# Expert sums of a mixture-of-experts step held with tokens on the partitions instead of channels

## The chip, the cores and the metric

The program runs on one core of a Trainium2 chip. The metric is the device time of one execution in microseconds (us). Engines are named as in the profile: PE (TensorE, with PEld for its weight loads), DVE (VectorE), ACT (ScalarE), POOL (GpSimd) and SP (SyncE, which here issues the weight transfers).

## The reference, cut to what matters

The program is one inference step of two layers over 264 tokens (256 of a prompt, 8 single-token samples) with 1024 channels. Each layer has a mixer and then a mixture of experts. Everything is float32.

```python
def moe(h, ...):                      # x: 264 x 1024
    scores = sigmoid(x @ w_router)    # 64 experts, top 8 of a token are kept
    combine[token, expert] = wts      # weights of the 8, zero elsewhere
    for each expert e:
        hw = silu(x @ w_gate[e]) * (x @ w_up[e]) * combine[:, e]
        routed = routed + hw @ w_down[e]
    shared = (silu(x @ ws_gate) * (x @ ws_up)) @ ws_down
    return routed + shared
...
f = moe(h, ...)
x = x + g2 * rmsnorm(f, ng[3])
```

## The kernel before, in words

Activations lie transposed, with channels on the partitions: `xT`, `hT` and the expert sums `yacc` are 128 x 8 x 264, where partition p and tile c stand for channel 8p + c. The experts are taken in 32 pairs per layer, with 64 slots for each expert of a pair, 128 slots in all (more rounds follow only if an expert has over 64 tokens; with these inputs there is one round per layer, so 64 pair turns in the program).

Order of the work is written out by hand, engine by engine, with counting semaphores. In a pair turn (the loop body of `moe` in the PE block, four turns unrolled as `b`):

- `choose` on DVE (L1710) builds the one-hot selector `slotsel` (88 tokens x 3 x 128 slots) from the ranks `posm`. `slots()` on PE transposes it in three pieces of 88 tokens into PSUM bank 4, and ACT's `slot_tokens` copies it to `selT` (slots x 264 tokens). `take_slots` on DVE (L1715, L1718) turns `selT` into token numbers, and POOL gathers those token rows by an indirect DMA (L610) into `xg`, two pairs ahead. A row in `h_rows` holds the 1024 channels and behind them the 64 expert weights of the token (`HROW` = 1088), which POOL writes in two DMAs (L595, L600).
- `take_weights` on DVE (L1723, L1724) copies the two weight columns of the pair from `xg` to `wt`.
- PE: gate product, `slots()`, up product, then the put-back of the pair before: eight matmuls of `gout[:, c::DT]` (stationary, 128 slots x 128 channels, every eighth channel) with `selT` (moving, 264 tokens) into three PSUM banks in turn. DVE adds each of them to `yacc` (`add_back`, L1729). Then PE transposes the hidden rows `ghid` (written by DVE at L1752, with `wt` as a factor) and the next pair's gathered rows (`rows_in`), and runs the down product in 512-column pieces. DVE and ACT copy its two halves to `gout` (L1756).
- SP reloads the ring of 12 one-megabyte slots as PE reports a unit used (`unit_used`).

All PE matmuls stand at one helper's line (L651), its transposes at L654, all ACT activations at L1181. In the trace a float32 matmul appears as two records.

Before the pairs, the shared expert's down product (`shd_mm`) fills `yacc`: eight tiles of two matmuls with strided stationary weights, copied by ACT. After them, `post(3)` or `post(7)` does the end norm: eight squares on DVE (L1388), `sum_squares` with a matrix of ones on PE, a square root on ACT (`root`), a reciprocal (L1381) and a wide product (L1417) on DVE, then eight updates of `xT` (L1422), each of which raises `y_done`. In layer 0 `pre(4)` follows tile by tile (ACT squares, `sum_squares(4)`); in layer 1 six transposed pieces are copied out by ACT and stored.

Of the kernel before, what the change touches and what calls it, by code (L numbers as in the profile page):

```python
# [21 lines left out]
P = 128  # L22
# [44 lines left out]
HROW = D + NE  # L67
# [3 lines left out]
CB_R = DT * (NPAIR + 1)  # L71
# [93 lines left out]
def build(nc, ins, outs):  # L165
# [13 lines left out]
    with ExitStack() as ctx:  # L179
# [96 lines left out]
        ACT_NORMS, DVE_NORMS = (2, 4, 6), (0, 1, 3, 5, 7)  # L276
# [20 lines left out]
        yacc = me.take(DT, T)  # L297
        xg = [me.take(HROW) for _ in range(2)]
        xgT = me.take(DT, P)
        slotsel = me.take(3, 2, CAP)  # L300
        selT = [me.take(T) for _ in range(4)]
        wt = me.take(4)
# [6 lines left out]
        comb = me.take(3, NE)  # L309
# [11 lines left out]
        mx.at = DT * T  # L321
# [36 lines left out]
        signals("round_set", "sel", "slot_tr", "selT_sb", "idx", "gather_go", "comb_ready", "gat_a", "gat_b", "xt_mm", "xt_sb", "wt_set", "gsil", "ghid",  # L358
# [3 lines left out]
        h_rows = [nc.dram_tensor(f"h_rows{l}", (T, HROW), F32).ap() for l in range(2)]  # L362
# [5 lines left out]
        def back_bank(c):  # L368

            return 5 + (c + 1) % 3  # L370
# [55 lines left out]
        def _(sp):  # L426
# [7 lines left out]
            def wait_used(n):  # L434
# [6 lines left out]
                elif kind == "gmi":  # L441
                    sp.wait_ge(S["z_mm1"], 2 * (n - U_GMI + 1))
                elif kind in ("abo", "gmo"):
                    sp.wait_ge(S["out_mm"], 8 * (l + 1))
                elif kind in ("shg", "shu"):
                    sp.wait_ge(S["sh_mm"], 2 * l + (1 if kind == "shg" else 2))
                else:
                    sp.wait_ge(S["shd_mm"], 8 * (l + 1))
# [75 lines left out]
        def _(pool):  # L524
# [3 lines left out]
            for name in ("ht_sb", "gsil", "ghid", "os_a", "os_b", "cb_add", "unit_used", "wt_set"):  # L528
                pool.sem_inc(S[name], ONE)
# [62 lines left out]
            def moe(l):  # L592

                pool.wait_ge(S["htr_sb"], 6 * l + 6)
                pool.dma_start(h_rows[l][:, 0:D].rearrange("(t p) d -> p t d", p=TR), htok[0:TR]).then_inc(S["htok_out"], 16)  # L595
# [3 lines left out]
                with nc.allow_non_contiguous_dma(reason="the weights of a token behind its row"):  # L599
                    pool.dma_start(h_rows[l][:, D:HROW].rearrange("(t p) e -> p t e", p=TR), comb[0:TR]).then_inc(S["htok_out"], 16)  # L600
                pool.wait_ge(S["htok_out"], 32 * (l + 1))
# [18 lines left out]
                with pool.Fori(first, end) as r:  # L620
                    with pool.Fori(0, NTURN) as i:
                        for b in range(EBODY):
                            pool.wait_ge(S["xt_mm"], r * XT_R + i * 8 + (2 * b + 2))
                            pool.wait_ge(S["wt_set"], r * NPAIR + i * EBODY + (b + 1) + ONE)
# [24 lines left out]
        def _(pe):  # L649
# [9 lines left out]
            def sum_squares(k):  # L659

                for c in range(DT):
                    if k in ACT_NORMS:
                        pe.wait_ge(S["sq_act"], DT * ACT_NORMS.index(k) + c + 1)
                    else:
                        pe.wait_ge(S["sq_ready"], DT * DVE_NORMS.index(k) + c + 1)
# [295 lines left out]
            def moe(l):  # L961
# [38 lines left out]
                def slots():  # L1000

                    for t in range(3):
                        last = tr(psum[:, 4, t * TR:(t + 1) * TR], slotsel[0:TR, t].rearrange("p a s -> p (a s)"))
# [13 lines left out]
                for m in range(DT):  # L1017
                    if m >= 2:
                        pe.wait_ge(S["shd_sb"], 8 * l + m - 1)
# [3 lines left out]
                    if m == 2:  # L1023
                        first_slots(first, 1)
                pe.wait_ge(S["shd_sb"], 8 * l + 8)
# [9 lines left out]
                with pe.Fori(first, end) as r:  # L1035
# [4 lines left out]
                    with pe.Fori(0, NTURN) as i:  # L1040
                        for b in range(EBODY):
# [29 lines left out]
                            for c in range(DT):  # L1071
                                pe.wait_ge(S["cb_add"], r * CB_R + i * 32 + (8 * b + max(c - 2, 0)) + ONE)
                                mm(psum[:, back_bank(c), 0:T], gout[:, c::DT], selT[(b + 3) % 4]).then_inc(S["cb_mm"], 1)
# [8 lines left out]
                            rows_in(xg[nb], r * CB_R + i * 32 + (8 * b + 6) + ONE)  # L1082
# [14 lines left out]
                    for c in range(DT):  # L1097
                        pe.wait_ge(S["cb_add"], r * CB_R + (DT * NPAIR + max(c - 2, 0)) + ONE)
                        mm(psum[:, back_bank(c), 0:T], gout[:, c::DT], selT[3]).then_inc(S["cb_mm"], 1)
                    pe.wait_ge(S["xt_sb"], (r + 1) * XT_R)  # L1100
                    with pe.If(r + 1 < end):
                        first_slots(r + 1, 0)
                        first_slots(r + 1, 1)

# [5 lines left out]
            sum_squares(3)  # L1110
# [55 lines left out]
            sum_squares(7)  # L1166

            for n in range(6):
# [4 lines left out]
                for c in range(4):  # L1173
                    last = tr(psum[0:TR, n % 2, c * P:(c + 1) * P], xT[:, half * 4 + c, t * TR:(t + 1) * TR])
# [4 lines left out]
        def _(act):  # L1179
# [93 lines left out]
            def moe(l):  # L1273
# [16 lines left out]
                def slot_tokens(jj):  # L1290
                    f(selT[jj], psum[:, 4, 0:T], ACT.Copy).then_inc(S["selT_sb"], 1)
# [3 lines left out]
                for m in range(DT):  # L1295
                    act.wait_ge(S["shd_mm"], 8 * l + m + 1)
                    f(yacc[:, m, :], psum[:, 2 + m % 2, 0:T], ACT.Copy).then_inc(S["shd_sb"], 1)
                    if m == 2:
# [8 lines left out]
                with act.Fori(first, end) as r:  # L1307
# [22 lines left out]
            outputs(0, yacc)  # L1330
# [3 lines left out]
            root(3)  # L1334
# [20 lines left out]
            root(7)  # L1355
            for n in range(6):
# [3 lines left out]
                f(out, psum[0:TR, n % 2, :].rearrange("p (c d) -> p c d", c=4), ACT.Copy).then_inc(S["fin_sb"], 1)  # L1360
# [3 lines left out]
        def _(dve):  # L1364
# [49 lines left out]
            def post(k, l, half, y, tile_ready=None):  # L1414
# [8 lines left out]
                dve.wait_ge(S["y_done"], DT * (2 * l + half + 1))  # L1423

# [223 lines left out]
            def moe(l):  # L1648
# [35 lines left out]
                V.tensor_tensor(comb[0:TR], g3(score), over(csum[0:TR], NE), ALU.mult).then_inc(S["comb_ready"], 1)  # L1684
# [21 lines left out]
                def choose(j2):  # L1706

                    iota = K[0:TR, C_IOTA:C_IOTA + CAP].unsqueeze(1).unsqueeze(1).broadcast_to([TR, 3, 2, CAP])
                    p = posm[0:TR, :, bass.ds(j2, 2)] if not isinstance(j2, int) else posm[0:TR, :, j2:j2 + 2]
                    V.tensor_tensor(slotsel[0:TR], iota, over(p, CAP), ALU.is_equal).then_inc(S["sel"], 1)  # L1710

                def take_slots(jj, count):

                    dve.wait_ge(S["selT_sb"], count)
                    V.tensor_tensor_reduce(sel_tok, selT[jj], K[:, C_IOTA:C_IOTA + T], 1.0, float(NO_ROW),  # L1715
# [118 lines left out]
```

## Time and profile before

| what | value |
|---|---|
| time, median of 3 runs | 1687.82 us (1683.09 to 1688.51) |
| profiled execution | 1685.53 us |
| its span, first to last instruction | 1683.8 us |
| PE busy | 1523.9 us (91%) |
| DVE busy | 633.3 us (38%) |
| ACT busy | 288.4 us (17%) |
| mean granted PE clock | 0.957 |

The span is what the trace covers; the profiled execution's own time is 1.73 us longer. A busy time is the union of an engine's records. A row of the timeline has start, length, engine, line, operation and the count of merged records; in brackets stands the idle time ahead of it and what ended it.

### The profile page before, as it was taken

The numbers are of one execution on the slowest core, as the hardware profiler recorded it, in microseconds if no ns is written. First come the engines' busy times: TensorE is split into PE (matmuls) and PEld (weight loads), VectorE is DVE, ScalarE is ACT, GpSimd is POOL, SyncE is SP. The second block draws the span as 40 slices with busy tenths as digits, with TensorE's granted clock in tenths as the row PEclk, the third lists the DMA queues.
The fourth block names the chain that finished last, engine by engine and source line by source line (L and its number), as shares of the span: only waits on it lengthen the run. The fifth ranks groups of instructions, "written<-read, shape, count | busy, mean of one in ns | idle before, by whom it ended". The sixth has DMA issues, their size and how long they took to land.

```text
span 1683.8 us, 28927 instructions
## 1 busy us (share of the span) xinstructions
PE 1523.9 (91%) x10866; PEld 1076.2 (64%) x10866; DVE 633.3 (38%) x1550; ACT 288.4 (17%) x589; POOL 180.2 (11%) x183
## 2 busy tenths in 40 slices
PE   5989882769999999999999699699999999999993
PEld 2657571657666666666666588576666666666662
DVE  2037653353333333333333432533333333333333
ACT  0012100031111111111112211311111111111111
POOL 0000499000000000000000000000000000000000
PEclk9999995879999999999999899799999999999996
DMA  9976840526999999999993831259999999999931
GB/s 378 358 289 262 323 153 7 198 110 228 407 396 414 409 409 400 400 402 398 408 401 137 337 124 53 109 212 397 397 410 403 408 406 405 404 407 406 393 150 26
DMA packets 80388, 519.19 MB, mean 308 GB/s; under 512 B 14290, under 2 KB 14498, under 8 KB 20176
## 3 DMA queue, kind: packets, MB, share of 16 engines
q1 hardware_dynamic: 68192, 494.07, 73.2%
q0 software_dynamic: 12144, 24.38, 4.3%
q8 instruction: 38, 0.62, 0.1%
q14 instruction: 14, 0.11, 0.0%
HBM read 533.10 MB, written 4.81 MB: 319 GB/s over the span
## 4 chain that ended last, share of the span: by engine, by line
PE 85%; POOL 6%; DVE 3%; DMA 3%; issue 1%; ACT 1%; SPq 0%; ACTq 0%; DVEq 0%; POOLq 0%
PE psum L651 78%; PE psum L654 7%; POOL arena L567 2%; DMA ring<-in_w_mod 1%; DMA ring<-in_ab_w_in 1%; DVE rstd L1381 1%; ACT arena L1181 1%; POOL arena L579 1%; POOL ring L578 1%; DVE arena L1417 1%; POOL arena L572 1%; POOL ring L576 1%; POOL ring L574 1%; POOL arena L575 0%; POOL arena L577 0%
## 5 line engine op out<-in xcount | busy, mean ns | idle before, releaser
L651 PE MATMUL psum<-ring,arena 128*64 128x256 f32 (+2 forms) x5552 | 704.9, 409 | 7.5 <-issue 5.2
L651 PEld LDWEIGHTS psum<-ring,arena 128*64 128x64 f32 (+1 forms) x5552 | 368.3, 137 | 297.7 <-issue 161.8
L1181 ACT ACTIVATE arena<-psum 128x512 f32<-128x512 f32 (+4 forms) x471 | 218.3, 498 | 1088.4 <-PE psum L651 553.2
L651 PE MATMUL psum<-arena 128*128 128x264 f32 (+2 forms) x2096 | 319.2, 322 | 7.5 <-DVE arena L1756 2.0
L651 PEld LDWEIGHTS psum<-arena 128*128 128x128 f32 (+1 forms) x2096 | 296.5, 238 | 40.3 <-issue 34.2
L1729 DVE TENSOR_TENSOR arena<-arena,psum 128x264 f32<-128x264 f32 x528 | 225.5, 430 | 44.9 <-PE psum L651 24.1
L651 PE MATMUL psum<-hT,ring 128*128 128x264 f32 x928 | 219.7, 396 | 21.0 <-DVE hT L1402 11.5
L651 PEld LDWEIGHTS psum<-hT,ring 128*128 128x128 f32 x928 | 179.4, 196 | 62.8 <-issue 17.9
L610 POOL DMA_INDIRECT arena<-h_rows,slot_idx x68 | 67.8, 996 | 995.2 <-DVE slot_idx L1718 995.2
L654 PE MATMUL psum<-K,arena 128*128 128x128 f32 (+4 forms) x962 | 125.8, 270 | 32.9 <-DMA arena<-out_scratch 30.0
L654 PEld LDWEIGHTS psum<-K,arena 128*128 128x128 f32 (+4 forms) x962 | 109.2, 146 | 65.0 <-DMA arena<-out_scratch 30.4
L1756 DVE COPY arena<-psum 128x512 f32<-128x512 f32 x64 | 44.3, 692 | 274.5 <-PE psum L651 274.5
L1715 DVE CUSTOM_DVE_ANT_0 arena<-arena,K 128x264 f32<-128x264 f32 x68 | 29.5, 433 | 196.1 <-ACT arena L1181 196.1
L1752 DVE SCALAR_TENSOR_TENSOR arena<-arena,psum 128x256 f32<-128x256 f32 x64 | 30.7, 480 | 163.8 <-PE psum L651 163.8
L651 PE MATMUL psum<-ring 128*32 128x512 f32 (+1 forms) x448 | 52.9, 570 | 18.8 <-DMA ring<-in_w_mod 15.3
L651 PE MATMUL psum<-arena,ring 64*64 64x64 f32 (+1 forms) x448 | 56.1, 302 | 9.4 <-DVE hT L1604 7.5
L651 PEld LDWEIGHTS psum<-arena,ring 64*64 64x64 f32 (+1 forms) x448 | 49.3, 184 | 15.1 <-DVE hT L1604 7.7
L651 PE MATMUL psum<-hT,K 128*128 128x264 f32 x120 | 37.7, 480 | 22.1 <-ACT hT L1181 18.7
L651 PEld LDWEIGHTS psum<-hT,K 128*128 128x128 f32 x120 | 28.4, 243 | 31.8 <-ACT hT L1181 20.0
L651 PEld LDWEIGHTS psum<-ring 128*32 128x32 f32 (+1 forms) x448 | 13.1, 117 | 44.3 <-issue 33.1
L1710 DVE TENSOR_TENSOR arena<-K,arena 88x384 f32<-88x384 f32 x68 | 37.1, 545 | 11.5 <-ACT arena L1181 9.2
L1181 ACT ACTIVATE ring<-psum 128x264 f32<-128x264 f32 (+2 forms) x21 | 10.2, 501 | 102.0 <-PE psum L651 95.8
(185 smaller groups left out, 563.0 us busy)
## 6 DMA issues: line engine op xcount, KB each, us to landing
ring<-in_moe_w_gate SPq DMA_DIRECT2D x128, 1024.0 KB, 9.2
ring<-in_moe_w_up SPq DMA_DIRECT2D x128, 1024.0 KB, 10.6
ring<-in_moe_w_down SPq DMA_DIRECT2D x128, 1024.0 KB
ring<-in_w_mod SPq DMA_DIRECT2D x48, 1024.0 KB, 8.4
ring<-in_ab_w_in SPq DMA_DIRECT2D x13, 1024.0 KB, 8.1
ring<-in_gm_w_in SPq DMA_DIRECT2D x8, 1024.0 KB, 6.1
ring<-in_ab_w_out SPq DMA_DIRECT2D x4, 1024.0 KB, 6.4
ring<-in_gm_w_out SPq DMA_DIRECT2D x4, 1024.0 KB, 4.8
```

What stands on the lines that cost most here:

```text
L567: step(nc.gpsimd.tensor_tensor(t[:, :, 0:n], t[:, :, 0:n], t[:, :, n:2 * n], ALU.add))
L572: step(nc.gpsimd.tensor_tensor(t, Sp, rows(kk_v, i0), ALU.mult))
L574: step(nc.gpsimd.tensor_tensor(Sp, Sp, rows(w_v, i0), ALU.mult))
L610: pool.indirect_dma_start(xg[jj % 2], None, h_rows[l], bass.IndirectOffsetOnAxis(slot_idx[:, jj:jj + 1], 0), bounds_check=T - 1, oob_is_er ...
L651: return nc.tensor.matmul(out, lhsT, rhs, start=start, stop=stop)
L654: return nc.tensor.transpose(out, in_, ident[0:in_.shape[0], 0:in_.shape[0]])
L1181: return nc.scalar.activation(out, in_, func, **kw)
L1710: V.tensor_tensor(slotsel[0:TR], iota, over(p, CAP), ALU.is_equal).then_inc(S["sel"], 1)
L1715: V.tensor_tensor_reduce(sel_tok, selT[jj], K[:, C_IOTA:C_IOTA + T], 1.0, float(NO_ROW), ALU.mult, ALU.add, idxf[:, jj:jj + 1]).then_inc(S ...
L1729: V.tensor_tensor(yacc[:, c, :], yacc[:, c, :], psum[:, back_bank(c), 0:T], ALU.add).then_inc(S["cb_add"], 1)
L1752: V.scalar_tensor_tensor(ghid, gsil, wt[:, b:b + 1], psum[:, 1, 0:DE], ALU.mult, ALU.mult).then_inc(S["ghid"], 1)
L1756: V.tensor_copy(gout[:, 512:D], psum[:, 3, :]).then_inc(S["os_b"], 1)
```

## The change

The sums `yacc` are held with tokens on the partitions: 88 tokens x 3 x 1024 channels. A put-back is six matmuls of `selT` (stationary, 128 slots x 88 tokens) with `gout` (moving, 512 contiguous channels), and `add_back` is six additions of 88x512. The shared expert's down product has six pieces of the same shape. The weight of a slot is computed by six one-column matmuls in `slots()`, the selector times the pair's columns of `comb` (copied to `cpair` by `choose`), into column 264 of PSUM bank 4; ACT copies it along with the selector. So `take_weights`, `wt`, the weight columns of `h_rows` and their DMA are gone. The end norm is done on token rows: one row sum of squares on DVE, two on ACT, a small square root and reciprocal, and three 88x88 diagonal matrices of the factors; 24 matmuls (`scaled_tiles`, stationary `yacc[0:TR, t, c::DT]`, moving the diagonal) scale and transpose back, and DVE adds each tile to `xT` from PSUM. `sum_squares(3)` and `sum_squares(7)` are gone.

```diff
-HROW = D + NE
+NBACK = 6
-        def back_bank(c):
-            return 5 + (c + 1) % 3
+        def back_part(c):
+            return c // 2, slice(c % 2 * 512, c % 2 * 512 + 512), 5 + c % 3
...
                 pool.wait_ge(S["htr_sb"], 6 * l + 6)
-                pool.dma_start(h_rows[l][:, 0:D]...)
+                pool.dma_start(h_rows[l]...)
...
-                pool.wait_ge(S["comb_ready"], l + 1)
-                    pool.dma_start(h_rows[l][:, D:HROW]..., comb[0:TR])
-                            pool.wait_ge(S["wt_set"], ...)
...
                 def slots():
                     for t in range(3):
-                        last = tr(psum[:, 4, t * TR:(t + 1) * TR], slotsel[0:TR, t]...)
+                        tr(psum[:, 4, t * TR:(t + 1) * TR], slotsel[0:TR, t]...)
+                    for t in range(3):
+                        for e in range(2):
+                            last = mm(psum[64 * e:64 * e + 64, 4, T:T + 1], slotsel[0:TR, t, e, :], cpair[0:TR, t, e:e + 1], t == 0, t == 2)
...
-                for m in range(DT):
+                for c in range(NBACK):
...
-                        last = mm(psum[:, 2 + m % 2, 0:T], mix_view(u0 + 2)[:, j, m::DT], shid[:, j, :], j == 0, j == 1)
+                        last = mm(psum[0:TR, 2 + c % 2, :], shid[:, j, t * TR:(t + 1) * TR], mix_view(u0 + 2)[:, j, cols], j == 0, j == 1)
...
-                            for c in range(DT):
-                                pe.wait_ge(S["cb_add"], r * CB_R + i * 32 + (8 * b + max(c - 2, 0)) + ONE)
-                                mm(psum[:, back_bank(c), 0:T], gout[:, c::DT], selT[(b + 3) % 4])
+                            for c in range(NBACK):
+                                t, cols, bank = back_part(c)
+                                pe.wait_ge(S["cb_add"], ... + (NBACK * b + max(c - 2, 0)) + ONE)
+                                mm(psum[0:TR, bank, :], selT[(b + 3) % 4][:, t * TR:(t + 1) * TR], gout[:, cols])
...
+            def scaled_tiles(l):
+                pe.wait_ge(S["diag_set"], l + 1)
+                for c in range(DT):
+                    for t in range(3):
+                        last = mm(psum[:, c % 7, t * TR:(t + 1) * TR], yacc[0:TR, t, c::DT], y_diag[0:TR, t, :])
+                    last.then_inc(S["yt_mm"], 1)
...
-            sum_squares(3)
+            scaled_tiles(0)
...
+                act.wait_ge(S["next"], end)
+                for t in (1, 2):
+                    last = f(htok[0:TR, t], yacc[0:TR, t], ACT.Square, scale=D ** -0.5, accum_out=y_ms[0:TR, t:t + 1])
+                f(y_ms[0:TR], y_ms[0:TR], ACT.Sqrt, bias=eps[0:TR, 0:1])
...
+            def add_experts(l):
+                V.tensor_tensor_reduce(htok[0:TR, 0], yacc[0:TR, 0], yacc[0:TR, 0], 1.0 / D, 0.0, ALU.mult, ALU.add, y_ms[0:TR, 0:1])
+                v(V.reciprocal(y_ms[0:TR], y_ms[0:TR]))
+                for t in range(3):
+                    last = V.tensor_scalar(y_diag[0:TR, t], ident[0:TR, 0:TR], y_ms[0:TR, t:t + 1], None, ALU.mult)
+                for c in range(DT):
+                    V.tensor_tensor(y_samp[:, c], y[:, NPR:T], g[:, c, 1:NSEQ], ALU.mult)
+                    V.scalar_tensor_tensor(xT[:, c, 0:NPR], y[:, 0:NPR], g[:, c, 0:1], xT[:, c, 0:NPR], ALU.mult, ALU.add)
+                    V.tensor_tensor(xT[:, c, NPR:T], xT[:, c, NPR:T], y_samp[:, c], ALU.add)
...
                 def choose(j2):
+                    V.tensor_copy(cpair[0:TR], comb[0:TR, :, cols])
                     V.tensor_tensor(slotsel[0:TR], iota, over(p, CAP), ALU.is_equal)
...
-                def take_weights(b, j2, count):
-                    V.tensor_copy(wt[0:64, b:b + 1], xg[b % 2][0:64, bass.ds(j2 + D, 1)])
-                    V.tensor_copy(wt[64:128, b:b + 1], xg[b % 2][64:128, bass.ds(j2 + (D + 1), 1)])
...
-                        V.tensor_tensor(yacc[:, c, :], yacc[:, c, :], psum[:, back_bank(c), 0:T], ALU.add)
+                        V.tensor_tensor(yacc[0:TR, t, cols], yacc[0:TR, t, cols], psum[0:TR, bank, :], ALU.add)
...
-            post(3, 0, 1, yacc)
+            add_experts(0)
...
-            post(7, 1, 1, yacc)
+            add_experts(1)
```

## Rows read from the trace of the kernel before

**Rows 1.** Busy time by stage: length, five engines with records, granted clock, DMA share, GB/s.

```profile
402.00:923.00 521.00, 520.85 (x3488) 348.44 (x3488) 185.98 (x508) 86.02 (x191) 31.74 (x32) 1.00 0.94 380
1118.00:1640.80 522.80, 522.69 (x3488) 349.49 (x3488) 185.98 (x509) 86.06 (x192) 31.74 (x32) 1.00 0.94 379
```

**Rows 2.** Timeline of PE over one pair turn of layer 0.

```profile
568.49 0.45 PE L654 MATMUL psum<-K,arena 88*128 88x88 f32 x3
568.86 3.67 PE L651 MATMUL psum<-ring,arena 128*64 128x256 f32 x32
572.47 4.22 PE L651 MATMUL psum<-arena 128*128 128x264 f32 x16
576.52 1.26 PE L654 MATMUL psum<-K,arena 128*128 128x128 f32 x10
577.72 7.11 PE L651 MATMUL psum<-ring,arena 128*64 128x512 f32 x48
584.76 0.45 PE L654 MATMUL psum<-K,arena 88*128 88x88 f32 x3
```

**Rows 3.** Groups by line and form, whole span: busy us, mean ns of one, idle before.

```profile
L651 PE MATMUL psum<-ring,arena 128*64 128x512 f32 x1024 | 233.8, 598 | 0.0
L651 PE MATMUL psum<-hT,ring 128*128 128x264 f32 x928 | 219.7, 396 | 21.0 <-DVE hT L1402 11.5 <-DMA ring<-in_ab_w_in 5.7 <-DVE hT L1646 3.8
L651 PE MATMUL psum<-ring 128*32 128x512 f32 x384 | 49.1, 625 | 18.8 <-DMA ring<-in_w_mod 15.3 <-issue 3.5
L651 PE MATMUL psum<-arena 64*64 64x64 f32 x1008 | 36.5, 223 | 5.4 <-DVE arena L1563 1.9 <-issue 1.5 <-DVE arena L1593 1.5
L651 PE MATMUL psum<-arena,K 88*88 88x64 f32 x36 | 3.1, 241 | 0.0
```

**Rows 4.** The same view, DVE and ACT.

```profile
L1567 DVE TENSOR_TENSOR arena<-arena,psum 128x512 f32<-128x512 f32 x10 | 6.9, 688 | 16.2 <-PE psum L651 16.2
L1752 DVE SCALAR_TENSOR_TENSOR arena<-arena,psum 128x256 f32<-128x256 f32 x64 | 30.7, 480 | 163.8 <-PE psum L651 163.8
L1723 DVE COPY arena<-arena 64x1 f32 x64 | 8.9, 139 | 1.3 <-PE psum L654 1.3
L1181 ACT ACTIVATE arena<-arena 128x1056 f32<-128x1056 f32 x3 | 3.1, 1077 | 0.0
```

**Rows 5.** Waits in total: engine and line, releaser, us, times, longest.

```profile
POOL arena L610 <- DVE slot_idx L1718: 995.2, 68, 15.4
DVE arena L1756 <- PE psum L651: 274.5, 64, 4.3
```

**Rows 6.** Timeline of PE from the shared expert's down product to the pairs, layer 0.

```profile
390.78 3.21 PE L651 MATMUL psum<-arena,ring 128*128 128x264 f32 x12 [0.68 <-issue]
393.83 0.39 PE L654 MATMUL psum<-K,arena 88*128 88x88 f32 x3
394.06 5.08 PE L651 MATMUL psum<-arena,ring 128*128 128x264 f32 x20
399.90 1.09 PE L654 MATMUL psum<-K,arena 128*128 128x128 f32 x8 [0.77 <-ACT arena L1181]
```

**Rows 7.** Timeline of the end of layer 0's experts.

```profile
924.15 4.22 PE L651 MATMUL psum<-arena 128*128 128x264 f32 x16 [1.01 <-DVE arena L1756]
929.85 3.83 PE L651 MATMUL psum<-hT,K 128*128 128x264 f32 x16 [1.48 <-DVE hT L1388]
939.91 6.00 PE L651 MATMUL psum<-hT,K 128*128 128x264 f32 x16 [6.24 <-ACT hT L1181]
945.95 0.48 ACT L1181 ACTIVATE rstd<-psum,eps 128x264 f32<-128x264 f32 x1 [3.32 <-PE psum L651]
```

**Rows 8.** Busy time by stage (columns as in rows 1), after layer 0's experts.

```profile
934.00:939.90 5.90, 0.00 (x0) 0.00 (x0) 5.50 (x7) 0.66 (x3) 0.00 (x0) 0.80 1.01 425
```

**Rows 9.** Timeline of the end of layer 1: last put-backs, last copy to the output.

```profile
1641.71 4.22 PE L651 MATMUL psum<-arena 128*128 128x264 f32 x16 [1.01 <-DVE arena L1756]
1663.98 2.00 ACT L1181 ACTIVATE arena<-psum 88x512 f32<-88x512 f32 x2 [0.30 <-PE psum L654]
```

More of the change, by code:

```diff
@@ L296, in build @@
         me = Arena(arena, 17600)
-        yacc = me.take(DT, T)
-        xg = [me.take(HROW) for _ in range(2)]
+        y0 = arena[:, 0:DT * T].rearrange("p (c t) -> p c t", c=DT)
+        yacc = me.take(3, D)
+        xg = [me.take(D) for _ in range(2)]
         xgT = me.take(DT, P)
         slotsel = me.take(3, 2, CAP)
-        selT = [me.take(T) for _ in range(4)]
-        wt = me.take(4)
+        selT = [me.take(T + 1) for _ in range(4)]
+        cpair = me.take(3, 2)
         idxf = me.take(4)
@@ L308, in build @@
         posm = me.take(3, NE + 4)
-        comb = me.take(3, NE)
+        comb = me.take(3, NE + 4)
+        y_ms, y_diag, y_samp = me.take(3), me.take(3, TR), me.take(DT, NSA)
         htok = me.take(3, D)
@@ L361, in build @@
         eload = [sem(f"eload{i}") for i in range(ESLOTS)]
-        h_rows = [nc.dram_tensor(f"h_rows{l}", (T, HROW), F32).ap() for l in range(2)]
+        h_rows = [nc.dram_tensor(f"h_rows{l}", (T, D), F32).ap() for l in range(2)]
         nrounds = ctx.enter_context(nc.sbuf_tensor("nrounds", [P, 2], mybir.dt.int32))
@@ L594, in moe @@
                 pool.wait_ge(S["htr_sb"], 6 * l + 6)
-                pool.dma_start(h_rows[l][:, 0:D].rearrange("(t p) d -> p t d", p=TR), htok[0:TR]).then_inc(S["htok_out"], 16)
+                pool.dma_start(h_rows[l].rearrange("(t p) d -> p t d", p=TR), htok[0:TR]).then_inc(S["htok_out"], 16)
                 for j in range(2):
                     step(nc.gpsimd.memset(xg[j], 0.0))
-                pool.wait_ge(S["comb_ready"], l + 1)
-                with nc.allow_non_contiguous_dma(reason="the weights of a token behind its row"):
-                    pool.dma_start(h_rows[l][:, D:HROW].rearrange("(t p) e -> p t e", p=TR), comb[0:TR]).then_inc(S["htok_out"], 16)
-                pool.wait_ge(S["htok_out"], 32 * (l + 1))
+                pool.wait_ge(S["htok_out"], 16 * (l + 1))
                 pool.wait_ge(S["round_set"], l + 1)
@@ L1165, in _ @@
             moe(1)
-            sum_squares(7)
+            scaled_tiles(1)
             for n in range(6):
@@ L1173, in _ @@
                 for c in range(4):
-                    last = tr(psum[0:TR, n % 2, c * P:(c + 1) * P], xT[:, half * 4 + c, t * TR:(t + 1) * TR])
+                    last = tr(psum[0:TR, 1 + n % 2, c * P:(c + 1) * P], xT[:, half * 4 + c, t * TR:(t + 1) * TR])
                 last.then_inc(S["fin_tr"], 1)
@@ L1290, in slot_tokens @@
                 def slot_tokens(jj):
-                    f(selT[jj], psum[:, 4, 0:T], ACT.Copy).then_inc(S["selT_sb"], 1)
+                    f(selT[jj], psum[:, 4, 0:T + 1], ACT.Copy).then_inc(S["selT_sb"], 1)
                 act.wait_ge(S["slot_tr"], first * SEL_R + 1)
                 slot_tokens(0)
[L1295 to L1298, printed above, removed]
+                for c in range(NBACK):
+                    t, cols, _ = back_part(c)
+                    act.wait_ge(S["shd_mm"], NBACK * l + c + 1)
+                    f(yacc[0:TR, t, cols], psum[0:TR, 2 + c % 2, :], ACT.Copy).then_inc(S["shd_sb"], 1)
+                    if c == 1:
                         act.wait_ge(S["slot_tr"], first * SEL_R + 2)
@@ L1328, in moe @@
                             slot_tokens(j)
-            outputs(0, yacc)
+                act.wait_ge(S["next"], end)
+                for t in (1, 2):
+                    last = f(htok[0:TR, t], yacc[0:TR, t], ACT.Square, scale=D ** -0.5, accum_out=y_ms[0:TR, t:t + 1])
+                last.then_inc(S["ss_mm"], 1)
+                act.wait_ge(S["ss_mm"], 4 * l + 4)
+                act.wait_ge(S["sq_ready"], SQ_FROM[4 * l + 3] + 1)
+                f(y_ms[0:TR], y_ms[0:TR], ACT.Sqrt, bias=eps[0:TR, 0:1]).then_inc(S["sd_ready"], 1)
+            outputs(0, y0)
             root(1)
@@ L1333, in _ @@
             moe(0)
-            root(3)
             pre(4)
@@ L1354, in _ @@
             moe(1)
-            root(7)
             for n in range(6):
@@ L1718, in take_slots, with add_back @@
                     V.tensor_copy(slot_idx[:, jj:jj + 1], idxf[:, jj:jj + 1]).then_inc(S["idx"], 1)
[L1720 to L1727 removed]
+                def add_back(base):
+                    for c in range(NBACK):
+                        t, cols, bank = back_part(c)
                         dve.wait_ge(S["cb_mm"], base + (c + 1))
[L1729 removed]
+                        V.tensor_tensor(yacc[0:TR, t, cols], yacc[0:TR, t, cols], psum[0:TR, bank, :], ALU.add).then_inc(S["cb_add"], 1)
                 choose(0)
```

84 lines of the change are left out of this document (48 added, 36 removed).

## The prediction, made before the changed kernel was run

> **What bounds the kernel now.** I read the busy time by stage first [rows 1]. The two pair loops take 521.0 and 522.8 us of the 1683.8 us span, 62%, and in both PE is busy all the time, at full granted clock (1.00). DVE is busy for 186 us of each. DMA is also near its limit (share 0.94), so the next question is which of the two sets the pace. The timeline of PE over one turn answers it [rows 2]: the records follow each other without a gap and the turn lasts 584.76 - 568.49 = 16.27 us. The wait list says the same from the other side: in all 64 turns DVE stands idle for up to 4.3 us until PE has finished the down product, and POOL's gather waits on DVE's indices (995.2 us), not on a transfer [rows 5]. So in the loop every ns added to PE's stream comes out 64 times, and work taken off DVE, POOL or DMA comes out nowhere.
>
> One turn on PE [rows 2]: three selector transposes 568.86 - 568.49 = 0.37 us, the up product 3.61, the put-backs 576.52 - 572.47 = 4.05, ten transposes 1.20, then down and the next gate product together 7.04, of which the gate product is another 3.61 and the down product 3.43.
>
> **What a matmul record costs.** Half the forecast hangs on this. A float32 matmul is two records. The put-back's sixteen records (128 stationary columns, 264 moving) take 4.05/16 = 253 ns each. The same shape with contiguous stationary columns takes 219.7/928 = 237 ns [rows 3], partly in slower-clock stages. The down product's 512-column records run two at a time, on two 64-column halves of the array: 3.43/8 = 429 ns per couple. The modulation's run four at a time, on 32-column strips: 49.1/96 = 511 ns per foursome [rows 3]. A foursome costs nearly what a couple costs, so they do run side by side, and one 512-column record by itself needs 427 ns or so, 0.835 ns a moving column, however few stationary columns it has. 264 x 0.835 = 220 ns, which leaves 17 ns on a contiguous record and 33 on a strided one.
>
> **The change, part by part.**
>
> *Put-backs (PE, on the path).* Six matmuls of 512 columns are 12 records: 12 x 0.428 = 5.13 us, against 4.05: **+1.08 us a turn**. The columns that stream rise from 8 x 264 = 2112 to 6 x 512 = 3072, because only 88 of 128 stationary columns are filled; the 16 x 33 ns that strided loads and starts cost today (0.53 us) is all there is to win. Lower bound: no overhead at all, 1.07. Upper: 17 ns left on each record, 1.28.
>
> *Slot weights (PE, on the path).* Six one-column matmuls, 12 records, stationary 88x64. No row shows such a record, so its weight load must be bounded. From below: four-at-a-time 64x64 records, 36.5/1008 = 36 ns. From above: the 88-token transposes with 128 stationary columns, 0.37/3 = 124 ns. Nearest is the 88x88 record at 3.1/36 = 86 ns [rows 3]; scaled to 64 columns it is 63 ns. 12 x 63 = **+0.75 us a turn** (0.43 to 1.49).
>
> *DVE.* Two copies of 0.14 go, one of about 0.15 comes (`cpair`), ahead of the selector; six additions at 0.69 (the 128x512 row) replace eight [rows 4]. Cover: DVE idles up to 4.3 us a turn before L1756. PE's put-back c waits for addition c - 3 (three banks): a put-back lasts 0.86 us, an addition 0.69, behind the 0.48 us of L1752, so DVE keeps up. Nothing; if an addition took over 0.86, PE would wait for the excess.
>
> *ACT.* One more column in a selector copy: nothing. The selector arrives 0.75 us later, and with it indices and gather, but the gather is a whole turn ahead of its use.
>
> *POOL and DMA.* The weight write and 256 bytes a row go. The gather waits for indices, not for the rows [rows 5]; nothing.
>
> *Shared down product (twice).* Today 390.78 to 399.14 with one selector in it [rows 6]. Then 24 records x 0.428 = 10.27 plus the transposes 0.37, and 0.75 twice for two selectors: end at 390.78 + 0.75 + 10.27 + 0.37 + 0.75 = 402.9, plus a larger last copy (0.2): **+4.0 us a layer**.
>
> *End of layer 0.* Today: put-backs start at 924.15, the second `sum_squares` ends at 945.9 [rows 7]. Then: put-backs end at 929.3. The additions, resets and the step to the squares take 1.3 (today 1.48 up to the first square's use [rows 7]); 930.6. ACT's two squares are 2.2 (1077 ns for 1056 elements [rows 4]); square root, reciprocal and three diagonals, five small dependent steps, an estimated 1.3: 934.1. `scaled_tiles` is 48 records of 88 moving columns with strided stationary columns. Bounds: 124 ns (contiguous load, the transposes of rows 2) and 253 ns (the strided put-back). I take 253, the one strided row: 12.1 us. PE has by then idled 4.8 us; in a like idle stretch of today the mean granted clock was 0.80 [rows 8], that is part of it at 1.2 instead of 2.4 GHz, and the `sum_squares` behind it took 6.00 us where the one at full clock took 3.83 [rows 7]. I add the same 2.2: 948.4. `sum_squares(4)` follows, 3.8 us as in the full-clock case [rows 7]: 952.2. **+6.3 us** (-1 to +16: all loads at 124 ns, or all of it at half clock).
>
> The strided loads are where a rule bears. The strided put-back record is 16 ns dearer than the contiguous one, little enough that its load may be nearly hidden under 264 moving columns; under 88 it is not. The Trainium skill's page "SBUF — State Buffer", section "Door 1: The DMA port swizzle", says that accesses which each cross into a new 16-byte line lose bandwidth. By that rule the 32-byte step of `yacc[0:TR, t, c::DT]` is slow, which is the 253 ns end; without it the tiles would take 6 us and the end of the layer would be about even.
>
> *End of layer 1.* The same to the end of `scaled_tiles`: 1641.71 + 24.25 = 1665.96. Then half a microsecond of transposes and six copies of 1.0 us, as today [rows 9]: 1672.6 against 1665.98, **+6.6 us**.
>
> **Sum.** 64 x (1.08 + 0.75) = 117.1, plus 8.0, 6.3 and 6.6: 138 us. On the profiled execution (1685.53 us; span 1683.8) that is 1823.5, rounded to **1824 us**. The median of the runs is 2.3 us above that execution. Changes under 0.3%, about 5 us, can't be told from none here.
>
> **Rivals.**
>
> *The put-backs go by records, not by columns (faster).* Place: PE's put-backs. If a lone 512-column record cost what the down product's do on the average (214 ns) or what today's put-back record costs (253 ns), 12 records would be 2.6 to 3.0 us. A turn would change by -1.48 to -1.01, plus 0.75, so 64 turns by -47 to -17 us; the shared product and the layer ends, shorter by the same records, come to +6 to +8 together: 1644 to 1677. It decides from about 0.26 us a record downwards. For it: the mean per record in the down product. Against it: the foursome of 32-column strips at 511 ns, which shows that those records overlap, and the step from the products' 256-column records (113 ns) to the 512-column ones (214 ns), a factor of 1.9. The Trainium skill's page "TensorE: Matmul & The Clock Gate", section "Back-to-back issue gap", has a rule of this kind: load-and-multiply pairs in a stream at about 81 ns for 128 columns and 131 ns for 512, so four times the columns for 1.6 times the time. By that rule the change would come out on this rival's side; the trace's factor of 1.9 for two times the columns speaks against it. Chance 0.04.
>
> *The one-column matmuls don't overlap (slower still).* If a small load can't start under the matmul ahead of it, each record costs its whole length, 241 ns for the 88x88 ones [rows 3]: 12 x 0.24 = 2.9 us a turn, 64 x 2.1 = 137 us more, 1961. Against it: those 88x88 records follow each other at 86 ns. Chance 0.07.
>
> *About even.* Put-back records at about 0.27 us, just between; no row stands for it. Chance 0.02.
>
> **How the numbers follow.** The forecast has 0.87. Its own bounds: slot weights -20 to +47 us, layer ends -14 to +20, put-backs up to +13. The range 1795 to 1875 takes in the low slot price with most of the low ends, and the high slot price with the likely ends. What lies out is the rivals (0.13) and some 0.07 of the forecast's corners. Slower 0.94 (forecast and the non-overlap rival), same 0.02, faster 0.04.
>
> **What would show it.** In the changed profile the turn should be about 18.1 us on PE, the put-backs' 88x512 records some 428 ns apart, the group of one-column records near 63 ns each; DVE's wait before L1756 should grow, the DMA rate in the loops fall from 380 GB/s [rows 1] to about 380 x 16.27/18.1 = 342. PE waiting for additions would mean that DVE was mis-sized; a turn of 16.3 us or less, that a lone record doesn't need 427 ns. The end of layer 0 should show PE idle for about 5 us, then 24 tile matmuls of over 10 us. The prediction is wrong if the loop isn't where the time comes, or if the records run at another rate.

## The result and the profile after

The changed kernel takes 1801.91 us (1797.98 to 1804.47), against 1688.16 for the kernel before: a ratio of 1.0677, 95% interval [1.0646, 1.0709]. It is slower by 114 us; 1824 was forecast. The profiled execution took 1803.64 us with a span of 1801.7, which is 118 us over the one of before, so the stages below add up to 118.

Busy time by stage in the changed kernel: length, then busy time and records of PE, PEld, DVE, ACT, POOL, then granted clock, DMA share, GB/s. From the end of the shared product to the last put-backs of layer 0, and the same in layer 1:

```profile
403.50:977.80 574.30, 572.14 (x3753) 296.30 (x3753) 204.71 (x416) 91.22 (x194) 31.52 (x32) 1.00 0.85 344
1180.60:1753.40 572.80, 570.64 (x3752) 295.74 (x3752) 204.76 (x416) 91.22 (x194) 31.63 (x32) 1.00 0.86 346
```

PE is as full as in [rows 1], at full clock, and the DMA rate has fallen from 380 to about 345 GB/s: still the same bound, more of it. Between the same two points the kernel before took 924.15 - 399.90 = 524.25 us in layer 0 [rows 6, 7]; now it is 574.3, 50 us more. Layer 1 has 47 more. That is 97 of the 118 us, and the timeline of PE over one turn shows in what:

```profile
606.54 0.45 PE L652 MATMUL psum<-K,arena 88*128 88x88 f32 x3
606.92 0.52 PE L649 MATMUL psum<-arena 88*64 88x1 f32 x12
607.30 3.65 PE L649 MATMUL psum<-ring,arena 128*64 128x256 f32 x32
610.88 5.39 PE L649 MATMUL psum<-arena 128*88 128x512 f32 x12
616.11 1.26 PE L652 MATMUL psum<-K,arena 128*128 128x128 f32 x10
617.30 7.11 PE L649 MATMUL psum<-ring,arena 128*64 128x512 f32 x48
624.34 0.45 PE L652 MATMUL psum<-K,arena 88*128 88x88 f32 x3
```

The starts are what to read; a merged length contains the overlap with the next group. The turn is 624.34 - 606.54 = 17.80 us, 1.53 more than in [rows 2]. Put-backs: 616.11 - 610.88 = 5.23 us against 4.05. One-column matmuls: 607.30 - 606.92 = 0.38. Everything else stands as it was.

The group of the additions, whole span (busy us, mean ns of one, idle before):

```profile
L1767 DVE TENSOR_TENSOR arena<-arena,psum 88x512 f32<-88x512 f32 x396 | 270.4, 683 | 93.4 <-PE psum L649 86.2
```

The additions on DVE (683 ns) wait for PE (86.2 us in all) and not the other way round: a put-back lasts 0.86 us. Waits in total (engine and line, releaser, us, times, longest), to be read beside [rows 5]:

```profile
POOL arena L609 <- DVE slot_idx L1761: 1107.1, 68, 16.8
DVE arena L1793 <- PE psum L649: 258.4, 64, 4.0
```

POOL still waits for the indices and DVE still for PE's down product, so PE still sets the turn. DVE's wait did not grow, as the prediction had it, but fell from 274.5 to 258.4 us, 0.25 us a turn: an addition of 512 columns takes 683 ns where one of 264 took 466 (3.73 us for eight), so that the last one ends later behind the last put-back. DVE has more work than before (204.7 us busy in a loop against 186.0 [rows 1]), and its idle time covers it.

The shared product now ends with the start of `rows_in` at 403.48 where it was at 399.90 [rows 6]; the first selector's transposes ahead of it start at 390.05 instead of 389.70, so 0.3 us came from stages ahead, and the product cost 3.2 us a layer. PE's timeline there in the changed kernel:

```profile
390.05 0.39 PE L652 MATMUL psum<-K,arena 88*128 88x88 f32 x3
...
394.93 0.52 PE L649 MATMUL psum<-arena 88*64 88x1 f32 x12
395.38 7.10 PE L649 MATMUL psum<-ring,arena 128*88 128x512 f32 x16
403.48 1.09 PE L652 MATMUL psum<-K,arena 128*128 128x128 f32 x8 [1.00 <-ACT arena L1195]
```

The end of layer 0, answering to [rows 7], rows of several engines picked from its timeline:

```profile
977.79 5.39 PE L649 MATMUL psum<-arena 128*88 128x512 f32 x12 [1.00 <-DVE arena L1793]
...
984.45 1.06 ACT L1195 ACTIVATE arena<-arena 88x1024 f32<-88x1024 f32 x1 [6.99 <-DVE arena L1799]
...
986.66 1.28 ACT L1195 ACT_TABLE_LOAD   x1
...
989.16 11.74 PE L649 MATMUL psum<-arena 88*128 88x88 f32 x48 [5.98 <-DVE arena L1452]
...
1000.69 6.46 PE L649 MATMUL psum<-hT,K 128*128 128x264 f32 x16
...
1007.19 0.48 ACT L1195 ACTIVATE rstd<-psum,eps 128x264 f32<-128x264 f32 x1 [5.17 <-PE psum L649]
```

From the start of the last put-backs to the square root of the next norm: 1007.19 - 977.79 = 29.4 us, before 945.95 - 924.15 = 21.8. That is 7.6 more; at the end of layer 1 it is 6.4 more, up to the last copy to the output. The parts of the 29.4 us are the put-backs (5.4), 6.0 us in which PE is idle, 48 tile records in 11.5, and a sum of squares in 6.5. The granted clock in the last three of these stretches (columns as above):

```profile
983.20:989.10 5.90, 0.00 (x0) 0.00 (x0) 3.09 (x9) 3.77 (x6) 0.00 (x0) 0.71 1.00 422
989.20:1000.60 11.40, 11.40 (x48) 11.40 (x49) 4.42 (x21) 2.96 (x7) 0.00 (x0) 0.50 1.01 424
1000.70:1007.20 6.50, 6.45 (x17) 4.73 (x16) 0.63 (x3) 0.43 (x2) 1.52 (x2) 0.58 1.01 413
```

The clock falls while PE idles and stays at 0.50, that is 1.2 of 2.4 GHz, under all 48 tile records, though PE has no gap there.

The whole difference, stage by stage: loops 50.1 + 46.9, shared products 3.2 + 3.2, layer ends 7.6 + 6.4, and 0.5 in stages that the change doesn't touch: 117.9 us.

### The profile page after: what moved, and what is told of

Its sections match the earlier page's. It is cut to its first block, busy times and chain, and to the rows that moved or that the text cites. A ratio compares the mean times of both kernels' runs of the same rounds, so it can differ in the third digit from the quotient of the medians.

```text
span 1801.7 us, 29438 instructions
## 1 busy us (share of the span) xinstructions
PE 1650.6 (92%) x11466; PEld 975.5 (54%) x11466; DVE 661.0 (37%) x1380; ACT 300.7 (17%) x593; POOL 177.8 (10%) x181
## 4 chain that ended last, share of the span: by engine, by line
PE 86%; POOL 5%; DMA 3%; DVE 3%; issue 1%; ACT 1%; SPq 0%; DVEq 0%; ACTq 0%; POOLq 0%
PE psum L649 80%; PE psum L652 6%; POOL arena L569 1%; DMA ring<-in_w_mod 1%; ACT arena L1195 1%; DMA ring<-in_ab_w_in 1%; POOL arena L574 1%; POOL ring L578 1%; POOL arena L581 1%; POOL ring L580 1%; POOL ring L576 1%; DVE rstd L1401 1%; POOL arena L577 0%; POOL arena L579 0%; DVE arena L1684 0%
## 5 line engine op out<-in xcount | busy, mean ns | idle before, releaser
L649 PE MATMUL psum<-ring,arena 128*64 128x256 f32 (+3 forms) x5600 | 724.8, 410 | 10.4 <-issue 8.1
L649 PEld LDWEIGHTS psum<-ring,arena 128*64 128x64 f32 (+2 forms) x5600 | 376.1, 137 | 304.5 <-issue 176.2
L649 PE MATMUL psum<-arena 64*64 64x64 f32 (+3 forms) x2744 | 454.5, 333 | 18.1 <-DVE arena L1452 12.0
L1195 ACT ACTIVATE arena<-psum 128x512 f32<-128x512 f32 (+6 forms) x467 | 226.3, 505 | 1187.9 <-PE psum L649 594.5
L649 PEld LDWEIGHTS psum<-arena 64*64 64x64 f32 (+3 forms) x2744 | 208.2, 151 | 242.0 <-issue 198.4
L1767 DVE TENSOR_TENSOR arena<-arena,psum 88x512 f32<-88x512 f32 x396 | 270.4, 683 | 93.4 <-PE psum L649 86.2
L649 PE MATMUL psum<-hT,ring 128*128 128x264 f32 x928 | 221.0, 397 | 18.3 <-DVE hT L1422 11.5
L1793 DVE COPY arena<-psum 128x512 f32<-128x512 f32 x64 | 44.3, 692 | 258.4 <-PE psum L649 258.4
L649 PE MATMUL psum<-arena,ring 64*64 64x64 f32 (+1 forms) x384 | 39.1, 281 | 7.5 <-DVE hT L1644 6.9
L649 PE MATMUL psum<-hT,K 128*128 128x264 f32 x88 | 29.8, 509 | 12.8 <-ACT hT L1195 12.5
L649 PEld LDWEIGHTS psum<-arena,ring 64*64 64x64 f32 (+1 forms) x384 | 33.2, 156 | 13.1 <-DVE hT L1644 7.0
L649 PEld LDWEIGHTS psum<-hT,K 128*128 128x128 f32 x88 | 22.4, 261 | 20.3 <-ACT hT L1195 13.3
```

The lines of the kernel that those rows point to most:

```text
L649: return nc.tensor.matmul(out, lhsT, rhs, start=start, stop=stop)
L1195: return nc.scalar.activation(out, in_, func, **kw)
L1767: V.tensor_tensor(yacc[0:TR, t, cols], yacc[0:TR, t, cols], psum[0:TR, bank, :], ALU.add).then_inc(S["cb_add"], 1)
L1793: V.tensor_copy(gout[:, 512:D], psum[:, 3, :]).then_inc(S["os_b"], 1)
```

## The experiments

Two questions led: is a put-back really paid by its moving columns, and what sets the tile records at the end of a layer?

### One part alone: slot weights from the selector

The edit puts only this part of the change into the kernel before; `take_weights`, the weight columns of the rows and their DMA go, as in the change:

```diff
 def slots():
+    for t in range(3):
+        for e in range(2):
+            last = mm(psum[64 * e:64 * e + 64, 4, T:T + 1], slotsel[0:TR, t, e, :], cpair[0:TR, t, e:e + 1], t == 0, t == 2)
...
-V.scalar_tensor_tensor(ghid, gsil, wt[:, b:b + 1], psum[:, 1, 0:DE], ...)
+V.scalar_tensor_tensor(ghid, gsil, selT[b][:, T:T + 1], psum[:, 1, 0:DE], ...)
```

> The kernel before with one part of the change alone: slot weights from the selector (six one-column matmuls), rows gathered without weights; sums and end norm as before. Theory: what the one-column matmuls add to PE's stream is paid in full and nothing removed comes back: in the changed kernel's turn they take 0.35 to 0.37 us, so 64 x 0.36 = 23 us and about 1.5 us ahead of the loops: 1688 + 25 = 1713 us, ratio 1.015, turn 16.64 us. Rival (the removed row weights, their write, their bytes in the gather and the two copies on DVE are worth something): under 1700 us.

Measured: 1708.4 us, ratio 1.0122 [1.0089, 1.0155]. PE over a turn:

```profile
609.10 0.45 PE L650 MATMUL psum<-K,arena 88*128 88x88 f32 x3
609.48 0.52 PE L647 MATMUL psum<-arena 88*64 88x1 f32 x12
609.85 3.65 PE L647 MATMUL psum<-ring,arena 128*64 128x256 f32 x32
613.43 4.22 PE L647 MATMUL psum<-arena 128*128 128x264 f32 x16
617.49 1.26 PE L650 MATMUL psum<-K,arena 128*128 128x128 f32 x10
...
625.72 0.45 PE L650 MATMUL psum<-K,arena 88*128 88x88 f32 x3
```

The turn is 16.62 us, 0.35 more than in [rows 2], and 0.37 of it is the twelve one-column records (609.48 to 609.85); the put-backs are as before at 4.06. So nothing that this part removes came back: the cover of DVE, POOL and DMA holds. The rival is out; the ratio that the theory gave, 1.015, lies inside the interval.

### Fewer columns, fewer tokens

Two kernels cut the put-backs of the changed kernel, and the additions on DVE with them, in one direction each.

```diff
# cols384
-mm(psum[0:TR, bank, :], selT[...][:, t * TR:(t + 1) * TR], gout[:, cols])
+mm(psum[0:TR, bank, 0:384], selT[...][:, t * TR:(t + 1) * TR], gout[:, narrow(cols)])
# tokens64
-mm(psum[0:TR, bank, :], selT[...][:, t * TR:(t + 1) * TR], gout[:, cols])
+mm(psum[0:64, bank, :], selT[...][:, t * TR:t * TR + 64], gout[:, cols])
```

> The changed kernel with put-backs (and their additions) of 384 of the 512 columns; a quarter of the channels of the expert sums is left out. Theory (a record is paid by its moving columns, 0.835 ns each): 12 x 128 x 0.835 ns = 1.28 us less a turn, turn 16.5 us, 66 put-back groups: -85 us, 1717 us. Rival (paid by record, whatever its columns): no change, 1802 us. Rival (DMA sets the pace as soon as PE is faster): a turn over 16.8 us.

> The changed kernel with put-backs (and additions) of 64 instead of 88 tokens in each third, columns as they are; the expert sums of the other tokens are left out. Theory (stationary columns are free, an idle part of the array costs as much as a used one): turn 17.8 us, 1802 us. Rival (a record's cost follows its stationary columns or its products): 64/88 of 5.23 us, 1.4 us less a turn, 1708 us.

Measured: cols384 1717.87 us, ratio to before 1.0189 [1.0152, 1.0227]; tokens64 1804.31 us, ratio 1.0702 [1.066, 1.0744], against 1.0677 [1.0646, 1.0709] for the uncut kernel. PE's timeline, cols384:

```profile
609.43 0.45 PE L656 MATMUL psum<-K,arena 88*128 88x88 f32 x3
...
613.76 4.10 PE L653 MATMUL psum<-arena 128*88 128x384 f32 x12
617.70 1.26 PE L656 MATMUL psum<-K,arena 128*128 128x128 f32 x10
...
625.93 0.45 PE L656 MATMUL psum<-K,arena 88*128 88x88 f32 x3
```

tokens64:

```profile
613.55 5.32 PE L649 MATMUL psum<-arena 128*64 128x512 f32 x12
618.81 1.38 PE L652 MATMUL psum<-K,arena 128*128 128x128 f32 x10
```

Three quarters of the columns take 617.70 - 613.76 = 3.94 us instead of 5.23, a factor of 0.753. Three quarters of the tokens take 5.26: no change. A record is paid by its moving columns, 12 x 128 columns for 1.29 us, and stationary columns that are left empty are not given back. With that the faster rival (payment by record) is out. So is DMA as the pace at a turn of 16.5 us: the turn is 625.93 - 609.43 = 16.50 us, and PE's sum gives 17.80 - 1.29 = 16.51.

### The kernel before with contiguous put-back operands

The prediction took the strided stationary operand as worth little. The edit orders `gout` by channel tiles when it is copied out of PSUM:

```diff
+gout_d = gout.rearrange("p (c d) -> p d c", c=DT)
-f(gout[:, 0:512], psum[:, 2, :], ACT.Copy)
+f(gout_d[:, 0:64, :], psum[:, 2, :].rearrange("p (d c) -> p d c", c=DT), ACT.Copy)
-V.tensor_copy(gout[:, 512:D], psum[:, 3, :])
+V.tensor_copy(gout_d[:, 64:128, :], psum[:, 3, :].rearrange("p (d c) -> p d c", c=DT))
-mm(psum[:, back_bank(c), 0:T], gout[:, c::DT], selT[...])
+mm(psum[:, back_bank(c), 0:T], gout[:, c * P:(c + 1) * P], selT[...])
```

> The kernel before with the rows of gout kept in the order of the channel tiles (the copies out of PSUM write every eighth place), so that the put-backs' stationary operand is contiguous; nothing else. Theory (the strided weight load costs the 16 ns by which the strided record is longer than the contiguous one, 253 against 237 ns): 16 x 16 ns = 0.26 us less a turn, put-backs 3.8 us, turn 16.0 us, 66 groups: -17 us, 1671 us, ratio 0.990. Rival (the stride costs nothing and the 33 ns over the columns are the price of a full 128-column load): 1688 us. Rival (the copies with strided writes come onto the path): slower than 1688 us.

Measured: 1658.14 us, ratio 0.9838 [0.981, 0.9866]: faster than both kernels. PE's timeline over a turn and at the last put-backs of layer 0; below it the group of DVE's copy in the kernel before and in this one:

```profile
610.55 0.45 PE L655 MATMUL psum<-K,arena 88*128 88x88 f32 x3
...
614.53 3.83 PE L652 MATMUL psum<-arena 128*128 128x264 f32 x16
618.20 1.26 PE L655 MATMUL psum<-K,arena 128*128 128x128 f32 x10
...
626.43 0.45 PE L655 MATMUL psum<-K,arena 88*128 88x88 f32 x3
...
910.45 3.82 PE L652 MATMUL psum<-arena 128*128 128x264 f32 x16 [1.60 <-ACT arena L1182]
```

```profile
L1756 DVE COPY arena<-psum 128x512 f32<-128x512 f32 x64 | 44.3, 692 | 274.5 <-PE psum L651 274.5
L1757 DVE COPY arena<-psum 128x512 f32<-128x512 f32 x64 | 83.9, 1310 | 274.7 <-PE psum L652 274.7
```

Put-backs take 3.67 us, 229 ns a record instead of 253, and the turn 15.88. The gain, 0.39 us a turn, is 1.5 times the forecast of 0.26, which set a mean over short stretches (253) against one that includes stages at a lower clock (237 [rows 3]). The starts of the single records in the two traces show its two parts. Within a put-back, records with the strided operand start 240 ns apart and those with the contiguous one 222.5, which makes 0.26 us over fifteen of the sixteen steps; the step from the first record to the second is 453 ns against 327, another 0.13. DVE's copy is now 1310 ns instead of 692 and delays nothing inside the loop, because the gate and up products of the next pair stand between it and its reader; only the last put-backs of a layer wait, 1.60 us, now for ACT's copy, instead of 1.01 [rows 7].

### What sets the tile records

Three versions of the changed kernel differ only in the norm at the end of a layer (and in the order of `gout`'s columns):

```diff
# tiles_dense, tiles_both: gout and yacc in the order of the channel tiles
-mm(psum[:, c % 7, t * TR:(t + 1) * TR], yacc[0:TR, t, c::DT], y_diag[0:TR, t, :])
+mm(psum[:, c % 7, t * TR:(t + 1) * TR], yacc[0:TR, t, c * P:(c + 1) * P], y_diag[0:TR, t, :])
# tiles_warm, tiles_both: ahead of the wait for the diagonals
+for _ in range(7):
+    mm(psum[:, 2, :], ones, K[:, 0:512])
# tiles_both: ahead of ACT's wait for the end of the loop
+f(y_samp[0:TR, 0, 0:1], eps[0:TR, 0:1], ACT.Sqrt, bias=eps[0:TR, 0:1])
```

> The changed kernel with the columns of gout and of the sums kept in the order of the channel tiles, so that the stationary operand of the 48 tile records at the end of a layer is contiguous. Theory A (the stride sets the 238 ns of those records, as the prediction took it): the records fall towards the 124 ns of a contiguous load, the tiles from 11.4 to some 6 us, two layer ends shorter by some 5 us each. Theory B (the granted clock of 0.50 in that stage sets it; the router's records with 88 stationary columns take 152 ns at 0.50, and 152 x 128/88 = 221): they stay at 220 to 240 ns, the tiles at 10.6 to 11.4 us. Pair turns: 17.8 us in both, the loop untouched.

> The changed kernel with seven matmuls of 512 columns (constants, into a PSUM bank that nobody reads) between the last put-backs and the tiles, where PE was idle for 6.0 us; their products are not used. Theory A (the stride sets the tile record): it stays at 238 to 253 ns whatever the clock, tiles 11.4 to 12.1 us. Theory B (the clock sets it): at 1.00 the record falls to 124 to 150 ns, and DVE's 0.8 us a tile sets the pace: tiles some 7 us, layer end 4 us earlier. A third way: the clock falls again under the tiles themselves, and little is won.

> The changed kernel with contiguous tiles and the seven filling matmuls together, and with a square root on one element ahead of ACT's wait for the end of the loop, so that the table for the square root is loaded under the last put-backs (1.28 us stood on the path after the squares). Theory A: tiles some 6 us in this run as in the first. Theory B: tiles 6.5 to 7 us, paced by DVE at 0.8 us a tile, as in the second run or better. Both: the table load is gone from the path, 1.3 us a layer; all together some 6 us at the end of each layer, so 1790 us; the loop with its 17.8 us turns keeps it far over the kernel before.

Measured: 1803.66 and 1802.28 us (one execution each, so only their stages are read), and for tiles_both 1794.76 us, ratio 1.063 [1.0609, 1.065]. Busy time by stage, the stretch of the tile records in tiles_dense; then in tiles_warm, with the fill ahead of them and two pieces of the stretch by themselves; then in tiles_both, with the sum of squares behind them. The third figure from the end is the granted clock:

```profile
991.50:1001.80 10.30, 10.30 (x49) 10.30 (x49) 4.41 (x21) 2.92 (x7) 0.00 (x0) 0.50 1.01 423
```

```profile
981.80:987.80 6.00, 6.00 (x15) 2.41 (x13) 3.06 (x9) 3.77 (x6) 0.00 (x0) 1.00 1.03 429
987.90:999.40 11.50, 11.50 (x49) 11.50 (x49) 4.41 (x21) 2.96 (x7) 0.00 (x0) 0.65 1.01 425
987.90:990.90 3.00, 3.00 (x14) 3.00 (x13) 0.63 (x3) 0.42 (x1) 0.00 (x0) 1.00 1.01 426
991.90:999.40 7.50, 7.50 (x33) 7.50 (x33) 3.15 (x15) 2.32 (x6) 0.00 (x0) 0.50 1.02 425
```

```profile
990.90:996.20 5.30, 5.30 (x49) 5.30 (x48) 4.24 (x20) 2.54 (x6) 0.00 (x0) 1.00 1.00 422
996.30:999.90 3.60, 3.60 (x17) 2.80 (x16) 0.70 (x4) 0.84 (x2) 1.52 (x2) 1.00 1.00 419
```

| 48 tile records | PE idle ahead of them | PE filled ahead of them |
|---|---|---|
| strided operand | 11.4 us, 238 ns, clock 0.50 | 11.5 us, 240 ns, clock 0.65 |
| contiguous operand | 10.3 us, 215 ns, clock 0.50 | 5.3 us, 110 ns, clock 1.00 |

Neither theory holds alone. With a strided operand the record takes 238 to 240 ns at either level: in tiles_warm the clock is 1.00 under the fill and for the first 3 us of the stretch and 0.50 from 991.9 on, and in both parts the records start 235 to 241 ns apart, but for the first step (306). That is also the step of 240 ns inside the strided put-backs of the kernel before, with 264 moving columns instead of 88. With a contiguous one it takes what the clock gives: 215 ns at 0.50, 110 at 1.00. So there are two limits of nearly the same size, and taking away either one shows almost nothing; only both together halve the stretch. In tiles_warm the clock falls again under the strided records; in tiles_both it doesn't, and the sum of squares behind takes 3.6 us instead of 6.5. DVE has no idle time between tiles there, at 0.67 us each (0.8 were expected), and PE's six records of a tile take as long.

The third part of tiles_both, the early square root, won nothing by itself: the diagonals are ready at 989.7, but the fill occupies PE until 990.9, and the tiles start 11.2 us after the last put-backs did (11.4 in the changed kernel). The end of layer 0, measured as above, takes 20.35 us in this run, from 979.65 to 1000.00; that is 1.4 less than in the kernel before, which has no fill. So with both limits gone this stretch is not the dearer one any more. The strided copies give some of it back (the last put-backs wait 1.59 us instead of 1.00), and the total stays 5 us above the 1790 that were expected.

The page "SBUF — State Buffer" of the Trainium skill, section "Door 1: The DMA port swizzle", has strided reads that change the 16-byte line at each access lose bandwidth. The runs agree at the high clock (240 against 110 ns, a factor of 2.2); at the low clock the loss is only 238 against 215.

### Both findings in the kernel before

```diff
 # before_dense, in sum_squares(k)
                 last.then_inc(S["ss_mm"], 1)
+                if k:
+                    for _ in range(6):
+                        mm(psum[:, 2, :], ones, K[:, 0:512])
```

> The kernel before with contiguous put-back operands (as in before_dense, 0.984 of before) and, behind each sum of squares but the first, six matmuls of 512 columns on constants into a free PSUM bank, whose products are not used, to keep PE at work while the other engines finish a norm. Theory (in the norm stages PE falls to the granted clock 0.5 because it idles for 6 to 7 us, as the filled gap of tiles_both suggests): the three second sums of squares fall from 5.6, 5.6 and 6.5 to 3.8 us, the router's two stages from 7.3 to about 4.1 us, part of the projection behind layer 0 comes back: 12 to 15 us in all, 1645 us, ratio 0.975. Rival (the fill runs at the low clock itself or stands in the way of the next real matmul): 1658 us or slower. The pair loop is untouched, 15.88 us a turn, in both.

Measured: 1642.18 us, ratio 0.9741 [0.9714, 0.9767], the fastest of all. PE's timeline around the norms behind layer 0:

```profile
908.80 3.83 PE L652 MATMUL psum<-hT,K 128*128 128x264 f32 x16 [1.48 <-DVE hT L1392]
912.46 5.31 PE L652 MATMUL psum<-K 128*128 128x512 f32 x12
918.86 3.83 PE L652 MATMUL psum<-hT,K 128*128 128x264 f32 x16 [1.09 <-ACT hT L1185]
922.53 5.31 PE L652 MATMUL psum<-K 128*128 128x512 f32 x12
929.47 10.95 PE L652 MATMUL psum<-hT,ring 128*128 128x264 f32 x48 [1.63 <-DVE hT L1406]
```

The fill ends 1.1 and 1.6 us ahead of the next real matmul, so it delays none. The same two stretches, second sum of squares and 48 projection records, by stage: first in before_dense, then here.

```profile
925.80:931.40 5.60, 5.57 (x16) 4.16 (x16) 2.29 (x6) 2.75 (x7) 1.51 (x2) 0.68 1.01 423
938.20:951.30 13.10, 13.10 (x48) 10.83 (x49) 0.00 (x0) 1.31 (x3) 0.00 (x0) 0.82 0.59 228
```

```profile
918.90:922.50 3.60, 3.60 (x16) 3.07 (x17) 2.22 (x6) 2.68 (x7) 1.07 (x2) 1.00 1.02 428
929.50:940.20 10.70, 10.70 (x48) 9.14 (x49) 0.00 (x0) 1.31 (x3) 0.00 (x0) 1.00 0.90 337
```

At the granted clock 1.00 instead of 0.68, the second sum of squares takes 3.83 us instead of 5.57 (6.00 in [rows 7]); the projection, at 1.00 instead of 0.82, takes 10.95 instead of 13.33. The router's 48 records, not shown, fell from 7.30 to 3.97 us in each layer. The mean granted clock over the span rose from 0.954 to 0.975.

## Why the prediction was right, and where its terms were off

The direction, the bound and the mechanism held. PE's stream sets the turn, the put-backs are paid by columns (cols384, tokens64), and the savings on DVE, POOL and DMA come out nowhere (slotw_alone). The time, 1801.9, lies in the range of 1795 to 1875, 7 us above its low end. By the steps:

- **Put-backs**: +1.08 us a turn forecast, +1.18 measured, inside its bounds (1.07 to 1.28). The records start some 430 ns apart, as forecast; the first step, 500 ns, costs another 0.07.
- **Slot weights**: the mis-sized term. +0.75 us was forecast, with bounds of 0.43 to 1.49; it is 0.37 to 0.38, 31 ns a record and below the lower bound. The step that failed was to count twelve records of 63 ns one after another. The matmuls of the two experts write two 64-partition halves, and in the trace their records start in couples, 7 ns apart, with 58 ns from couple to couple (79 between the first two). Six couples at 62 ns are the 0.37 us: a couple costs what the prediction took for one record. It had read such couples in the down product and did not carry them over. 64 x 0.37 = 24 us, where the whole gap between the sum (1823.5) and the profiled execution (1803.64) is 20; the other terms come to +4.
- **DVE, ACT, POOL, DMA at nothing**: right, shown by slotw_alone.
- **Shared product**: +4.0 a layer forecast, 3.2 measured; two selectors at 0.37 less each.
- **Layer ends**: +6.3 and +6.6 forecast, 7.6 and 6.4 measured, but the parts were other ones, so that the totals came near is luck. The tiles took 11.5 and not 14.3 us: 238 ns a record, not 253, because the 253 included the start of each short stretch, and the low clock cost the strided records nothing. The sum of squares behind them took 6.5 and not 3.8, because the clock stayed low under the tiles. The way to the diagonals took 6.0 us of idle PE instead of 4.8, as ACT loaded a table of 1.28 us on the path between the squares and the square root; before, that load stood under the last put-backs. The prediction didn't have that load.
- **A side remark that was wrong**: that 17 ns remain on a contiguous record and strides therefore cost 16. On the mean of a put-back, before_dense has 9 and 24. It doesn't change the verdict on this change: its twelve contiguous records cost 5.23 us and the sixteen contiguous ones of before_dense 3.67.

Of the signs named ahead, the put-back records (428 ns), the DMA rate (342 forecast, 344 and 346 GB/s measured) and the tiles of over 10 us came as said; the turn (18.1 forecast, 17.80) and the one-column records did not, for the reason above, and DVE's wait fell where it should have grown.

The rival on the other side needed a record of 260 ns or less, and the even case one of 0.27 us; cols384 and the turn give 436 ns on the mean. The rival of one-column records that don't overlap needed 241 ns each; they take 31. The page "TensorE: Matmul & The Clock Gate" of the Trainium skill, section "Back-to-back issue gap", would have the time rise more slowly than the columns; 328 ns at 384 columns and 436 at 512 are a factor of 1.33 for 1.33 times the columns, so that rule doesn't hold for these float32 records.

What stays open: tiles_both starts at the high clock and keeps it, tiles_dense starts at the low one and stays there, with the same records; no run tells which feature of the stretch decides that. Nor does a run tell what sets the 58 ns of a couple of one-column records. A token layout that fills 128 stationary columns (128, 128 and 8 tokens) was not tried.

## What to carry to other kernels

Where PE sets the pace, count moving columns: a layout is worth moving columns times records, and stationary columns that stay empty are paid in full. Put the axis that fills 128 exactly (here the channels, 8 x 128) on the stationary side and the odd one (264 tokens) on the moving side; if the stationary operand is strided, have the engine that copies it out of PSUM write it in order, where that copy has slack. Around a stage in which PE waits for small work of others, look at the granted clock of the next matmuls: here a fill that ended a microsecond ahead of them was worth 16 us of 1658.

## What was not expected of the hardware

- One-column float32 records with their own loads of 88x64, written to the two halves in turn, start in couples 7 ns apart, a couple each 58 ns: 31 ns a record over a stream of twelve.
- A strided load (step 32 bytes) of 128 columns paces records at 238 to 240 ns at either clock level, with 88 moving columns and with 264 at the high level; a contiguous one with 88 moving columns at 110 ns at 2.4 GHz and 215 at 1.2.
- At the end of a layer the granted clock stayed at 0.50 for 11.4 us while PE had a record in flight all the time.
- A copy of 128x512 out of PSUM that writes every eighth place takes 1310 ns on DVE instead of 692.
